# Attention in units of two heads, with scores on row halves and a deeper stagger, in a kernel of four transformer layers

### Which function is being tuned?

```python
# neighbourhood: 16 heads of 64; 512 queries on an 8 x 64 grid, 256 context keys
s_lat = einsum('bnqhd,brnkhd->bhnqrk', qr, kb) + bias      # 8 rows x 32 columns of keys, masked
s_ctx = einsum('bnqhd,bchd->bhnqc', qr, kc)
p = softmax(concatenate([s_lat, s_ctx], -1), -1)
o = p_lat @ vb + p_ctx @ vc ;  y = o @ w_out
# hybrid layer: h = rms_norm(x) ; z = h @ w_in
o_a = dilated window attention, 12 heads of 64 in groups of dilation 1, 4 and 16
      (the groups weighted by softmax over their log-sum-exp)
o_b = rg_lru(conv4(xb)) * gelu(gb)          # recurrence over the 512 tokens, 512 channels
o_c = block attention, 8 heads of 64 (causal within blocks of 256 keys, with bias)
merged = sigmoid(g0) * (o_a @ p_a) + sigmoid(g1) * (o_b @ p_b) + sigmoid(g2) * (o_c @ p_c)
x = x + merged @ w_out ; then the gated feed-forward part
```

### What was edited?

Two heads with the same 128 queries make one unit. Its score matmuls are issued in pairs, head 0 on rows 0 to 63 and head 1 on rows 64 to 127 of TensorE, into banks of their own; maximum and reciprocal handle both heads at once. The stagger is deeper: scores of unit t, then, in further background pieces, transposes and values of unit t-1, with weighting of unit t behind them. Bank 3 is taken from the products, which now go round three banks, and holds the value products. The last neighbourhood attention runs under seven of the eight slices of the first three output products, whose last slices follow; the last block attention runs under the first products of the merge. The recurrent tails are queued at the end instead of put first, with an input and gate buffer for every tile and two sets of the others, and the tiles of v are turned within the background work. The transposed weights have one buffer instead of three.

```diff
-NRAW, NSPLIT, AHEAD = 3, 3, 2
+NRAW, NSPLIT, AHEAD, NLIN = 3, 3, 2, 3
+OUT_TICKS = 6
+MOBA_TICKS = {"moba_q": 5, "moba_k": 5, "moba_v": 3}
...
-    na_p = [m.sb(f"na_p{i}", [P, NCTX + NB]) for i in range(2)]
-    na_pt = [m.sb(f"na_pt{i}", [P, NCTX + NB]) for i in range(2)] + [cond[:, 0:NCTX + NB]]
+    na_p = [m.sb(f"na_p{i}", [P, 2, NCTX + NB]) for i in range(2)]
+    na_pt = m.sb("na_pt", [P, 2, NCTX + NB])
...
-    p2 = [m.sb(f"p2_{i}", [P, DIL_KEYS]) for i in range(2)]
-    pt2 = [m.sb(f"pt2_{i}", [P, DIL_KEYS]) for i in range(2)]
+    p_start = m.at
+    dil_p = [m.sb(f"dil_p{i}", [P, 2, DIL_KEYS]) for i in range(2)]
+    dil_pt = cond[:, 0:2 * DIL_KEYS].rearrange("p (e c) -> p e c", e=2)
+    m = Map(nc, p_start, END)
+    moba_p = [m.sb(f"moba_p{i}", [P, 2, NLAT]) for i in range(2)]
+    moba_pt = m.sb("moba_pt", [P, 2, NLAT])
     c = Map(nc, ctx_start, ctx_end)
...
-    lru = {n: c.sb(f"lru_{n}", [P, NLAT + (3 if n == "x" else 0)]) for n in ("x", "g", "xc", "r", "ig", "a", "s", "u")}
+    lru = {n: [c.sb(f"lru_{n}{i}", [P, NLAT]) for i in range(2)] for n in ("r", "ig", "a", "s")}
     gate_w = c.sb("lru_gate_w", [P, 2, LRU_TILES, P])
-    pt2.append(c.sb("pt2_2", [P, DIL_KEYS]))
+    lru["x"] = [c.sb("lru_x", [P, NLAT + 3])]
+    lru["u"] = [tmp[:, i, :] for i in range(2)]
+    m = Map(nc, merge_start - 8 * 4 * NLAT, merge_start)
+    for n in ("g", "xc"):
+        lru[n] = [m.sb(f"lru_{n}{i}", [P, NLAT])[:, :] for i in range(LRU_TILES)]
     c = Map(nc, ctx_start, ctx_end)
     moba_q = [c.sb(f"moba_q{i}", [P, NLAT]) for i in range(2)]
     moba_k = [c.sb(f"moba_k{i}", [P, NLAT]) for i in range(2)]
     moba_v = [c.sb(f"moba_v{i}", [P, 4, P]) for i in range(2)]
...
+    def unit(number, p, pt, keys, o, make_head):
+        u = Unit()
+        u.n, u.pt, u.keys = number, pt, keys
+        u.p = p[number % 2][:, :, 0:keys]
+        u.neg, u.denominator, u.inverse = softmax_cols(number % 2)
+        u.o, u.o_bank = o, banks[3][:, 0:P]
+        u.heads = []
+        for e in range(2):
+            h = Head()
+            h.rows, h.p = slice(64 * e, 64 * e + 64), u.p[:, e, :]
+            make_head(h, e)
+            u.heads.append(h)
+        return u
+    def na_unit(pair, n):
...
+            h.q, h.ctx_keys = q[h.rows, n * P:(n + 1) * P], k[h.rows, 0:NCTX]
+            h.keys = grid(k[h.rows, NCTX:NTOK])[:, :, BAND0[n]:BAND0[n] + BAND]
+            h.ctx_bank, h.lat_bank = banks[4 + e][:, 0:NCTX], rc(banks[4 + e][:, NCTX:NCTX + NB])
...
+    def turns(name, u):
+        nt = min(4, u.keys // P)
+        steps = [[(6, 0, 0, 1, nt), (7, 1, 0, 1, nt)]]
+        if name == "dil":
+            steps.append([(6, 0, 4, 2, 2)])
+        return steps
+    TURNS = {"na": 2, "dil": 3, "moba": 2}
...
-            o = banks[n % 4][:, 0:TOKENS[g]]
+            o = banks[n % NLIN][:, 0:TOKENS[g]]
+            first, end = part or (0, kt)
             T.wait_ge(s["w_used"], sched.item_of(block) + 1)
-            if n >= 4:
-                by, count = sched.evicted[n - 4]
+            if n >= NLIN and first == 0:
+                by, count = sched.evicted[n - NLIN]
                 T.wait_ge(s[f"{by}_evicted"], count)
             ticked = 0
-            for k in range(kt):
+            for k in range(first, end):
...
-        def attend(name, jobs, scores_of, turn_of, v_ready):
-            def values(pair):
-                number = pair[0].n // 2
-                T.wait_ge(s[f"{name}_turned_copied"], turn_of(pair[1], None))
-                T.wait_ge(*v_ready)
-                free(7, (s[f"{name}_o_lo"], number + 1))
-                nv = len(pair[0].vals)
-                for x in range(nv):
-                    for job in pair:
-                        mm = matmul(banks[7][job.rows, 0:P], job.vals[x], job.pt[:, x * P:(x + 1) * P], start=x == 0, stop=x == nv - 1)
-                mm.then_inc(s[f"{name}_valued"], 1)
-            for step in range(len(jobs) + 2):
-                if step < len(jobs):
-                    scores_of(jobs[step])
-                if step % 2 == 1 and step > 1:
-                    values(jobs[step - 3:step - 1])
-                if 0 <= step - 1 < len(jobs):
-                    job = jobs[step - 1]
-                    T.wait_ge(s[f"{name}_weighted"], job.n + 1)
-                    turn_of(job, True)
-                yield
-        def turn(job, count, groups, name):
-            if count is None:
-                return (job.n + 1) * len(groups) if name != "moba" else job.n + 1
-            for i, (bank, c0, first, nt) in enumerate(groups):
-                free(bank, (s[f"{name}_turned_copied"], job.n * len(groups) + i + 1))
-                at = banks[bank]
-                for x in range(nt):
-                    t = transpose(at[:, c0 + x * P:c0 + (x + 1) * P], job.p[:, (first + x) * P:(first + x + 1) * P], ident[:, :])
-                t.then_inc(s[f"{name}_turned"], 1)
+        def attend(name, units, scores_of, v_ready, v_tiles=None):
+            for t in range(len(units) + 1):
+                if t < len(units):
+                    scores_of(units[t])
+                    yield
+                if t == 0:
+                    if v_tiles:
+                        v_tiles()
+                    yield
+                else:
+                    u = units[t - 1]
+                    T.wait_ge(s[f"{name}_weighted"], u.n + 1)
+                    count = TURNS[name] * u.n
+                    for step in turns(name, u):
+                        for bank, e0, first, heads, nt in step:
+                            count += 1
+                            turn(name, u, bank, e0, first, heads, nt, count)
+                        yield
+                    values(name, u, v_ready)
+                    yield
+        def turn(name, u, bank, e0, first, heads, nt, count):
+            free(bank, (s[f"{name}_turned_copied"], count))
+            for x in range(heads * nt):
+                at = (first + x % nt) * P
+                t = transpose(banks[bank][:, x * P:(x + 1) * P], u.heads[e0 + x // nt].p[:, at:at + P], ident[:, :])
+            t.then_inc(s[f"{name}_turned"], 1)
+        def values(name, u, v_ready):
+            T.wait_ge(s[f"{name}_turned_copied"], TURNS[name] * (u.n + 1))
+            T.wait_ge(*v_ready)
+            free(3, (s[f"{name}_o_lo"], u.n + 1))
+            nv = len(u.heads[0].vals)
+            for x in range(nv):
+                for e, h in enumerate(u.heads):
+                    mm = matmul(banks[3][h.rows, 0:P], h.vals[x], u.pt[:, e, x * P:(x + 1) * P], start=x == 0, stop=x == nv - 1)
+            mm.then_inc(s[f"{name}_valued"], 1)
...
-            def scores_of(job):
+            def scores_of(u):
                 T.wait_ge(*ev("na_q", pair, LAT))
                 T.wait_ge(*ev("na_k", pair, CTX))
-                (o0, q, k0), (o1, _, k1) = job.products
-                free(4, (s["na_ctx_copied"], job.n + 1))
-                matmul(o0, q, k0, start=True, stop=True)
-                free(5, (s["na_biased"], job.n + 1))
-                matmul(o1, q, k1, start=True, stop=True).then_inc(s["na_scored"], 1)
-            turn_of = lambda job, count: turn(job, count, [(6, 0, 0, 4)], "na")
-            return attend("na", jobs_of(na_job, pair), scores_of, turn_of, (s["na_v"], 3 * pair + 3))
+                free(4, (s["na_biased"], 2 * u.n + 2))
+                free(5, (s["na_ctx_copied"], 2 * u.n + 2))
+                for h in u.heads:
+                    matmul(h.ctx_bank, h.q, h.ctx_keys, start=True, stop=True)
+                for h in u.heads:
+                    mm = matmul(h.lat_bank, h.q, h.keys, start=True, stop=True)
+                mm.then_inc(s["na_scored"], 1)
...
+            ready = lambda k: (s["na_o_lo"], 4 * k + 4)
+            for o in range(NLIN):
+                product(("na_out", o, LAT), na_y, ready, OUT_TICKS, (0, KD - 1))
             bg.drain()
+            for o in range(NLIN):
+                product(("na_out", o, LAT), na_y, ready, 0, (KD - 1, KD))
+            for o in range(NLIN, KD):
+                linear(("na_out", o), ONLY_LAT, {LAT: na_y}, lambda g: ready)
...
+                for e in range(2):
+                    free(6 + e, (s["dil_biased"], 4 * u.n + e + 1))
+                    free(4 + e, (s["dil_biased"], 4 * u.n + e + 3))
+                for i in (1, 2):
+                    for h in u.heads:
+                        matmul(h.strided_bank[:, (i - 1) * P:i * P], h.q[i], h.keys[i], start=True, stop=True)
+                for h in u.heads:
+                    mm = matmul(h.wide_bank, h.q[0], h.keys[0], start=True, stop=True)
+                mm.then_inc(s["dil_scored"], 1)
...
         def second_mixers():
             dilated(0)
             bg.append(dil_attend(0))
             for k in range(LRU_TILES):
-                linear(("lru_x", k), ONLY_LAT, X, x_ready("mix"), 8)
-                linear(("lru_g", k), ONLY_LAT, X, x_ready("mix"), 8)
-                if k == LRU_TILES - 1:
-                    bg.drain()
```

(180 more changed lines are left out.)

323 lines of the change are left out of this document (128 added, 195 removed).

### Where does the old version spend its time?

The page is one execution under the profiler, slowest core; times in us unless marked ns, Lnnn a source line. Parts: engine busy times, 40 slices in busy tenths (PEclk is TensorE's granted clock), DMA queues, the critical chain, the costliest instruction groups (busy, mean ns, idle before and its releaser), DMA issues.

```text
span 3305.9 us, 37173 instructions
## 1 busy us (share of the span) xinstructions
PE 3106.5 (94%) x15120; PEld 2460.1 (74%) x15120; DVE 1534.0 (46%) x2293; ACT 998.4 (30%) x1637; POOL 307.6 (9%) x395
## 2 busy tenths in 40 slices
PE   6999999997999999979999899997989999999997
PEld 5878787875788888857777578884666678868886
DVE  6557342416655552355554533344454543343333
ACT  2222222123321212154443322223353432232222
POOL 2010100003300000133320200002000000000000
PEclk9999999997999999989998899998989989999999
DMA  5314121101344432111111243331121123323331
GB/s 218 121 58 152 48 67 39 58 29 62 107 126 128 125 119 61 61 40 48 49 46 39 78 124 121 96 94 60 55 72 48 52 66 95 102 77 96 96 96 64
DMA packets 82234, 271.99 MB, mean 82 GB/s; under 512 B 11407, under 2 KB 14777, under 8 KB 81408
## 3 DMA queue, kind: packets, MB, share of 16 engines
q1 hardware_dynamic: 73296, 248.55, 24.4%
q0 software_dynamic: 7280, 16.68, 1.7%
q10 hardware_dynamic: 1488, 4.38, 0.3%
HBM read 267.36 MB, written 8.95 MB: 84 GB/s over the span
## 4 chain that ended last, share of the span: by engine, by line
PE 83%; DVE 8%; ACT 5%; issue 2%; DMA 1%; POOL 0%; DVEq 0%; ACTq 0%
PE bank L550 23%; PE bank L551 23%; PE bank L553 20%; PE bank L555 3%; PE bank L663 3%; PE bank L596 2%; PE bank L715 1%; PE bank L737 1%; PE bank L754 1%; DVE small L1692 1%; DVE total L1445 1%; PE bank L637 1%; PE bank L638 1%; DVE x_lat_lo L1414 1%; PE bank L756 1%
## 5 line engine op out<-in xcount | busy, mean ns | idle before, releaser
L550 PE MATMUL bank<-x_lat_hi,w_hi 128*128 128x512 f32 x2128 | 867.4, 408 | 55.0 <-DVE x_lat_lo L1414 51.3
L551 PE MATMUL bank<-x_lat_lo,w_hi 128*128 128x512 f32 x2128 | 837.6, 394 | 0.0
L1358 DVE TENSOR_TENSOR w_lo<-w_raw,w_hi 128x1024 fp32r<-128x1024 f32 (+3 forms) x410 | 478.3, 1167 | 573.1 <-ACT w_hi L914 571.8
L553 PE MATMUL bank<-x_lat_hi,w_lo 128*128 128x512 f32 x1862 | 733.3, 394 | 0.0
L914 ACT ACTIVATE w_hi<-w_raw 128x1024 fp32r<-128x1024 f32 (+3 forms) x410 | 401.1, 979 | 530.7 <-PE bank L555 464.2
L550 PEld LDWEIGHTS bank<-x_lat_hi,w_hi 128*128 128x128 f32 x2128 | 405.3, 190 | 164.3 <-issue 59.7
L551 PEld LDWEIGHTS bank<-x_lat_lo,w_hi 128*128 128x128 f32 x2128 | 406.0, 191 | 79.9 <-issue 4.9
L553 PEld LDWEIGHTS bank<-x_lat_hi,w_lo 128*128 128x128 f32 x1862 | 354.4, 190 | 77.6
L550 PE MATMUL bank<-x_ctx_hi,w_hi 128*128 128x256 f32 x864 | 257.6, 298 | 3.2 <-DVE x_ctx_lo L1414 3.0
L551 PE MATMUL bank<-x_ctx_lo,w_hi 128*128 128x256 f32 x864 | 246.7, 286 | 0.0
L1369 DVE CUSTOM_DVE_ANT_0 dot_out<-w_raw,cond 128x1024 bf16<-128x1024 f32 x176 | 220.5, 1253 | 10.4 <-DMA w_raw<-in_ada 6.6
(11 more groups left out here) (326 smaller groups left out, 4245.0 us busy)
## 6 DMA issues: line engine op xcount, KB each, us to landing
w_raw<-in_w SPq DMA_DIRECT2D x180, 512.0 KB, 3.5
w_raw<-in_ada SPq DMA_DIRECT2D x88, 512.0 KB, 4.3
w_raw<-in_in SPq DMA_DIRECT2D x62, 512.0 KB, 3.6
w_raw<-in_ret_in SPq DMA_DIRECT2D x48, 512.0 KB, 3.6
w_raw<-in_na_qkv SPq DMA_DIRECT2D x24, 512.0 KB, 3.6
w_raw<-in_w SPq DMA_DIRECT2D x24, 384.0 KB, 2.9
w_raw<-in_ret_out SPq DMA_DIRECT2D x32, 256.0 KB, 2.5
scale_w<-in_ada_scale ACTq DMA_DIRECT2D x2, 2048.0 KB, 20.4
```

Source lines behind the costliest of these rows:

```text
L550: matmul(o, hi, x[0][:, k, :], start=k == 0, stop=False)
L551: matmul(o, hi, x[1][:, k, :], start=False, stop=False)
L553: matmul(o, lo, x[0][:, k, :], start=False, stop=False)
L1358: tensor_tensor(w_lo[:, slot, 0:n], w_raw[:, i % NRAW, 0:n], w_hi[:, slot, 0:n].bitcast(F32), ALU.subtract).then_inc(s["w_used"], 1)
```

### How long did it take before?

| | |
|---|---|
| median of 3 runs | 3308.63 us (3306.72 to 3310.9) |
| the profiled execution | 3307.44 us, span 3305.9 us |
| TensorE busy | 3106.5 us (94%) |
| TensorE weight loads busy | 2460.1 us (74%) |
| VectorE busy | 1534.0 us (46%) |
| ScalarE busy | 998.4 us (30%) |
| chain that ended last, TensorE | 83% |

### What did the forecast say?

TensorE was taken to bound the kernel where the change acts. Gains of 55 + 29 + 24 less 10 us make 98 us, taken as 80 us for reappearing waits: 3229 us, range 3185 to 3280 us.

### Faster or slower?

The kernel now needs 3.1% less time.

The kernel after takes 3205.24 us (median of 4 runs, 3203.62 to 3207.13), against 3307.68 us for the kernel before in the same rounds. The ratio is 0.9688, with a 95% interval of 0.9674 to 0.9701. 102 us went, where 80 were forecast, and the time lies inside the predicted range of 3185 to 3280 us.

What follows compares the result with a forecast made beforehand.

Steps and rivals of the forecast that it cites:

- Scores: Score matmuls of two heads overlap on row halves in the neighbourhood stage and behind it: 55 of 157 us go, an estimated 35%.
- Stagger: About three background pieces before a unit's transposes instead of one: 4 + 10 us of waits on weighted scores and last copies go.
- Waits in the hybrid layer's mixers: Behind the neighbourhood stage, 10 us of waits on weighted scores and last copies and 15 us on the recurrent convolution go.
- Endings: Products under the two exposed attention endings bring back about 4 + 5 us of idle and 15 us of clock, 24 us.
- The costs: Three instead of four product banks and more changes between background and products cost an estimated 10 us.
- waits that would reappear: Part of the removed waits comes back elsewhere, so the summed gain of 98 us was taken as 80 us.

### Why the forecast of faster was right, and which of its terms were not

**The main cause.** The score matmuls of two heads, each on 64 of TensorE's 128 rows, now run at the same time: eight instructions take 1.07 us where four took 1.06 us. TensorE's busy time on all scores fell from 142 to 67 us. This pays only because the stagger became deeper in the same change, that is, because more work of TensorE lies between a unit's scores and the transposes that need its softmax. With the pairing alone put into the neighbourhood and block attention of the kernel before, the time was 3301.7 us (ratio 0.9981) or 3309.1 us (1.0005), by how the banks were laid out. With the pairing taken from three quarters of the units of the kernel after, it was 3251.3 us, 46 us more. With the pairing kept and the transposes put back right behind one piece of products, it was 3462.9 us, 258 us more. Two further pieces were measured alone: the placing of the last attentions under later products gains 23 us, and the third product bank costs 4 us.

**Scores: right mechanism, too small.** The prediction said that 55 of 157 us would go, an estimated 35%, because pairs would overlap as the value products seemed to. The 157 us count some time twice: taken together, the scores were busy for 142 us before and 67 us after, 75 us less. From the pieces of the timeline it is 32 units at 1.06 us, 8 at 2.1 us and about 16 us in the block attention, some 67 us at equal clock. The term was mis-sized by the price of an overlapped instruction. It was read as 0.125 us from two groups of value products, 38.4 and 25.5 us. The two heads of a step use two of three buffers, and one of the three has another name; so the groups are for the most part two heads of the same step, and they run at the same time. With both groups taken together, the kernel before shows in its attention stage (PE busy us and instructions stand behind the length):

```profile
1440.00:1833.00 393.00, 38.54 (x512) 30.17 (x512) 0.97 0.16 47
```

That is 0.075 us each. In the timeline the two heads' value products start within 0.01 us of each other (1481.76 us both). The overlap of the column halves was complete already, and the scores could have been expected to halve.

The Trainium skill, TensorEngine Tiling (Array Packing), Overview, gives a small dimension of 64 or less, as the contraction is here, a speedup of up to 2 times. The same page of the Trainium skill says in Restrictions and Gotchas, under Gotcha 1 (PSUM Pressure), that different row tiles write to different PSUM banks. The trace agrees with the first: 1.06 us for one head against 1.07 us for two. The change follows the second with banks 4 and 5 for the two heads; no run here shows what happens otherwise.

**Stagger: not a term of its own.** The prediction added 14 us for waits on weighted scores and on last copies to the gain of the scores. The two don't add. In the kernel before, the time between a head's scores and its transposes just covered its softmax: 3.2 us of waits in 64 heads. The softmax is a chain through VectorE and ScalarE (bias 0.65, maximum 0.69, exponential 0.72 and 0.19, reciprocal 0.16, weighting 0.51 us, with hand-overs between the engines), and it doesn't get shorter when TensorE does. With scores paired in the kernel before, TensorE was busy 36.5 us less on scores in the neighbourhood stage (74.9 to 38.4 us), and its idle time before transposes and value products grew by 35 us, to 25.5 us for weights and 16.2 us for copies in the main. VectorE was busy for only 161 of 305 us in the kernel before, so it seems to be the latency of the chain that counts and not its load. The deeper stagger puts four pieces of products into that gap, where the prediction counted about three: 11.4 us from a unit's first score to its first transpose (1503.33 to 1514.77 us), against 4.2 to 6.6 us before. The wait in the neighbourhood is 1.1 us in total although a unit of two heads has a longer chain.

**Waits in the hybrid layer's mixers: they moved.** The prediction took off 10 us of waits on weights and 15 us on the recurrent convolution. Some 4 us of the 14 us of waits on weights and copies lie in the exposed endings (0.8 us in the neighbourhood's, 3.5 us in the block attention's) and were counted there a second time. The convolution's wait is gone, 15.4 us to none. But TensorE's idle time in that stage fell only from 37.9 to 32.7 us. After, its waits from 2240 to 2592 us are these (us in total, times, longest):

```profile
PE bank L772 <- ACT vt L981: 8.7, 2, 8.0
PE bank L574 <- DVE w_lo L1418: 8.7, 2, 7.3
PE bank L765 <- ACT cond L1202: 8.5, 6, 2.7
PE bank L755 <- DVE dil_p L1835: 3.4, 2, 2.4
PE bank L755 <- DVE moba_p L1775: 2.5, 2, 1.3
```

The first two are in the main single stops of 8.0 and 7.3 us: a transpose of v behind a late copy by ScalarE, and products behind a late split of weights by VectorE. The first is no loss against the kernel before, where the same transposes waited 8.9 us in ten short waits; the wait on split weights was 0.6 us there. In the third, value products of the dilated attention wait for the copy of their transposed weights, which now have one buffer; that the single buffer makes the wait was not tried. Nor was it tried which part of the rebuilt queue makes the two stops, but it isn't the pairing: with the pairing taken from three quarters of the units they stand at 7.9 and 7.3 us.

In both stages together idle time fell by 14.5 us, and exposing the endings again brings 12.4 us of idle back over the whole span. So of the 29 us that the prediction took off for waits, little more than 2 us came outside the endings.

**Endings: right.** 24 us were forecast, 9 of idle time and 15 of clock; with both endings exposed again the kernel took 3228.4 us, 23 us more, 12 of them idle time of TensorE and 10.5 busy time. The granted clock there is 0.81 and 0.73, and 1.00 when products fill the gaps.

**The costs: 10 us forecast, 4 us measured for one part.** Three banks for the products, put into the kernel before alone, gave a ratio of 1.0012 (1.0003 to 1.0021), 4 us. Changes between background and products were not measured by themselves.

**Transposes and value products: no term.** The prediction left them at nothing. TensorE's busy time on the transposes of the weights fell from 79.4 to 58.9 us in the two stages, and on the value products from 67.5 to 60.2 us. At full clock little of this is time on the path: four transposes took 0.41 us before the next work began (1485.86 to 1486.27 us), and eight of two heads now take 0.79 us (1493.19 to 1493.98 us). The rest is the higher clock and the overlap at the edges of groups, which no run takes apart.

**The total.** Of 102 us, 46 are the pairing of three quarters of the units and 23 the hidden endings. The other 33 are worked out and not run: the paired remainder, 17 to 21 us, and the rest of the stagger, buffers, queue and clock, less the bank. That the forecast of 80 us came fairly close is in part luck: the scores were set 12 us too low (55 against some 67 us), the waits some 27 us too high (29 against about 2 us), and a further 18 us had been taken off the sum for waits that would reappear. With the measured sizes, and 4 us for the bank, the sum comes to some 88 us. The 14 us beyond it are open; transposes, value products and the clock outside the endings are the candidates.

### What carries over to other kernels?

Before a piece of work of the leading engine is shortened, look at what its length covers. If the engine waits a few us for a chain of others right behind it, the chain is at its limit, and the saving can come back as waits until there is more independent work between the two; the distance and the saving belong into one term. In this kernel matmuls with a contraction of 64 came in pairs at the price of one where they followed each other on different row halves and into different banks. When groups of one line are priced, take the line as a whole: groups that run at the same time count the same time twice.

### What did the runs show of the hardware that was not expected?

Two row halves overlap fully here even in float32 and with strided operands: one head of the dilated attention takes 2.1 us from its first score to the next product (2328.28 to 2330.37 us in the kernel before), and a pair 2.1 us too (2276.76 to 2278.89 us in the kernel after). A short ending with gaps costs nearly as much again as its idle time: with the two endings exposed TensorE is idle for 12 us more, and the kernel takes 23 us more; the granted clock in the endings is 0.81 and 0.73.
